# Two 16-head attentions on one core: the even head's weighing moved ahead of the odd head's turns and the last score row

**Profiler page.** How to read it: one execution, slowest core, us unless ns; L and a number is a source line. 1 busy time by engine, 2 the same in 40 slices (tenths; PEclk the granted TensorE clock), 3 DMA queues, 4 the chain that set the end, 5 groups by cost and what they waited for, 6 DMA issues and landing times.

```text
span 2648.8 us, 31646 instructions
## 1 busy us (share of the span) xinstructions
PE 2619.7 (99%) x12415; PEld 2173.7 (82%) x12415; DVE 1027.4 (39%) x1363; ACT 938.4 (35%) x1301; POOL 1211.3 (46%) x620
## 2 busy tenths in 40 slices
PE   8999999999999999999999999999999999999998
PEld 7887888888888788888888888888888878888887
DVE  7986444112254464441122663311114255421212
ACT  4445343222234564432222423322224256322223
POOL 4746444444444554444444444444444455444442
PEclk9999999999999999999999999999999999999999
DMA  5443522233232214222332333323332322333231
GB/s 166 143 159 94 176 64 88 96 103 95 89 103 88 80 48 168 64 88 96 104 99 91 100 99 96 94 98 96 96 101 90 96 80 75 96 100 96 96 96 56
DMA packets 171439, 262.44 MB, mean 99 GB/s; under 512 B 16418, under 2 KB 80346, under 8 KB 170282
## 3 DMA queue, kind: packets, MB, share of 16 engines
q1 hardware_dynamic: 161018, 236.34, 28.0%
q10 hardware_dynamic: 10288, 24.26, 2.6%
HBM read 254.17 MB, written 11.61 MB: 100 GB/s over the span
## 4 chain that ended last, share of the span: by engine, by line
PE 95%; DVE 2%; ACT 1%; POOL 1%; issue 1%; DMA 0%; SPq 0%; DVEq 0%; ACTq 0%
PE ps L927 82%; PE ps L1189 2%; PE ps L1031 2%; PE ps L953 2%; PE ps L1050 2%; PE ps L1147 1%; PE ps L1172 1%; PE ps L1122 1%; PE ps L1093 0%; ACT w_hi L1273 0%; POOL w_lo L738 0%; PE ps L810 0%; PE ps L1154 0%; DVE h_lo L1742 0%; PE ps L1076 0%
## 5 line engine op out<-in xcount | busy, mean ns | idle before, releaser
L738 POOL TENSOR_TENSOR w_lo<-stage,w_hi 128x1024 fp32r<-128x1024 f32 x444 | 1079.3, 2439 | 1265.4 <-ACT w_hi L1273 1265.2
L1273 ACT ACTIVATE w_hi<-stage 128x1024 fp32r<-128x1024 f32 x444 | 462.6, 1055 | 1097.2 <-PE ps L927 1069.1
L927 PE MATMUL ps<-h_hi,w_hi 128*128 128x512 f32 x1848 | 723.7, 392 | 2.0 <-POOL w_lo L738 2.0
L927 PE MATMUL ps<-h_hi,w_lo 128*128 128x512 f32 x1848 | 719.2, 389 | 0.0
L927 PE MATMUL ps<-h_lo,w_hi 128*128 128x512 f32 x1848 | 719.1, 389 | 0.0
L927 PEld LDWEIGHTS ps<-h_hi,w_hi 128*128 128x128 f32 x1848 | 346.9, 188 | 76.1 <-ACT rstd L1277 2.4
L927 PEld LDWEIGHTS ps<-h_lo,w_hi 128*128 128x128 f32 x1848 | 346.9, 188 | 74.0 <-issue 2.4
L927 PEld LDWEIGHTS ps<-h_hi,w_lo 128*128 128x128 f32 x1848 | 346.8, 188 | 72.5
L927 PE MATMUL ps<-mid_hi,w_hi 128*128 128x512 f32 x992 | 386.0, 389 | 1.6 <-POOL w_lo L738 1.6
L927 PE MATMUL ps<-mid_hi,w_lo 128*128 128x512 f32 x992 | 385.9, 389 | 0.0
L927 PE MATMUL ps<-mid_lo,w_hi 128*128 128x512 f32 x992 | 385.9, 389 | 0.0
(11 more groups left out here) (252 smaller groups left out, 2786.1 us busy)
## 6 DMA issues: line engine op xcount, KB each, us to landing
stage<-in_ff_w SPq DMA_DIRECT2D x256, 256.0 KB, 2.9
stage<-in_ffn_w_gate SPq DMA_DIRECT2D x88, 256.0 KB, 2.8
stage<-in_ffn_w_up SPq DMA_DIRECT2D x88, 256.0 KB, 3.0
stage<-in_ffn_w_down SPq DMA_DIRECT2D x88, 256.0 KB, 2.8
stage<-in_conv_pw_w SPq DMA_DIRECT2D x48, 256.0 KB, 3.3
stage<-in_conv_w_in SPq DMA_DIRECT2D x48, 256.0 KB, 2.9
stage<-in_attn_w_qkv SPq DMA_DIRECT2D x48, 256.0 KB, 3.0
stage<-in_mem_wk SPq DMA_DIRECT2D x32, 256.0 KB, 3.0
```

The lines of the kernel that those rows point to most:

```text
L738: pool.tensor_tensor(w_lo[:, slot], stage[:, wo_stage(b, j, after)], w_hi[:, slot].bitcast(F32), ALU.subtract).then_inc(tile_lo, 1)
L927: last = pe.matmul(ps[:, banks[n], 0:width], lhs, mov, start=k == 0 and m == 0, stop=k == 2 * tiles - 1 and m == 2)
L1273: act.activation(w_hi[:, slot], stage[:, wo_stage(b, m, after)], ACT.Copy).then_inc(tile_hi, 1)
```

**Starting point.**

- median of 3 runs: 2650.83 us (2650.61 to 2651.4)
- profiled execution: 2650.61 us, span 2648.8 us
- mean granted clock of TensorE: 0.996 of full
- busy: TensorE, POOL, VectorE, ScalarE: 99%, 46%, 39%, 35%
- fox attention in the trace: about 887 to 991 us
- dil attention in the trace: about 2145 to 2240 us

**Task.**

```python
s = jnp.einsum("bqhd,bkhd->bhqk", qi, k).astype(jnp.float32) * scale
s = s + (ci[..., :, None] - c_bhs[:, :, None, :])
s = jnp.where(mask[None, None], s, -jnp.inf)
p = jax.nn.softmax(s, axis=-1)
return jnp.einsum("bhqk,bkhd->bqhd", p.astype(v.dtype), v)
```

**Change tried.** In both places where a weighing of an odd head is followed by other work before that of the even head, the even head's weighing is put right behind it. In the loop the new round is: score rows 0, 2, 3 of pair p; weighing of pair p - 2, odd, then even; turns of pair p - 1, odd; score row 1 of pair p; turns of pair p - 1, even. Ahead of tile 0 of the output group: weighing of pair 6, odd, then even; then the odd turns of pair 7. All waits inside `weigh`, `turn` and `scores` are as they were, and so are the streams of the other engines.

```diff
@@ -859,8 +859,8 @@
                         else:
                             pe.wait_ge(shifted, a.at("shifted", 2 * TB * heads))
                             weigh(heads - 2, ODD)
+                            weigh(heads - 2, EVEN)
                             turn(heads - 1, ODD)
-                            weigh(heads - 2, EVEN)
                     if j == 1:
                         if after == "mem":
                             turn(heads - 1)
@@ -1218,14 +1218,13 @@
                     scores(p, i)
                 if p >= 2:
                     weigh(p - 2, ODD)
+                    weigh(p - 2, EVEN)
                 if p == 1:
 
                     pe.wait_ge(psum_read, b.at("psum_read"))
                 if p >= 1:
                     turn(p - 1, ODD)
                 scores(p, SCORED[3])
-                if p >= 2:
-                    weigh(p - 2, EVEN)
                 if p >= 1:
                     turn(p - 1, EVEN)
```

**Predicted.** TensorE, busy 2619.7 of 2648.8 us, bounds the kernel, so lost cover ahead of even turns counts in full. Fox 1.79 + 5.05 + 0.22 and dil 1.79 + 6.10 + 0.20 add 15.2 to 2650.8: 2666.0 us, range 2662 to 2671.

**Effect.** Run time went up by 0.52%.

The changed kernel takes 2663.87 us (median of 5 runs, 2663.39 to 2665.21), the kernel before 2650.83 (5 runs, 2647.76 to 2651.4). The ratio is 1.0052, with a 95% interval of 1.0041 to 1.0063: 13.0 us slower. The profiled execution took 2663.87 us, with a span of 2662.1 against 2648.8 us. Lines behind the edit in the loop carry numbers one lower than before (L1735 is the old L1736, L1655 the old L1656), since the edit took out one line.

What follows compares the result with a forecast made beforehand.

Steps and rivals of the forecast that it cites:

- The wait, its place and its releaser: Even turns, each round: wait for VectorE's odd low part until +2.83 us, 0.85 us in fox, 1.06 in dil, 12 times.
- The round: Odd turns to odd turns in the loop: fox 9.36 to 10.37 us (+1.01), dil 8.49 to 9.71 (+1.22).
- the first one's release of 0.15 us: Even turns start 0.15 us after their low part ends; applied to both pieces, giving +2.83 and +3.65 us.
- The ends: Loop's last odd turns to the output group's first tile: fox 10.22 to 10.44 us, 0.22 later; dil 0.2 later.
- the 0.2 us wait: Even weighing at the end of fox: waits 0.2 us for the even low part, until +7.60 after the odd turns.
- the weighing at p = 2: First moved weighing in each attention's loop: the odd turns behind it start 1.79 us later.
- rival 1: Repeated pauses in the rounds bring TensorE's clock down: 2686 us, or 2668 to 2670 with one or two low stretches; 8%.
- rival 2: Even weighing becomes the place of the wait as even copies slip; 9 us more with 1.5 us slip, 2675; 4%.
- rival 3: Banks at the even turns are released earlier than the rows show, so rounds stay full: -1.6 us, 2649.2; 4%.
- rival 4: Clock no longer falls behind the openings: 5.1 us saved on top of the 1.6, 2644 us; 2%.
- three places where TensorE waits: Kernel before: even turns at pair 1 in fox (2.54 us) and dil (2.77), weighing behind fox's last even turns (0.39).
- three waits: Clock fell to 0.66 behind the openings' 2.5 to 2.8 us waits, stayed 1.00 after 1.56 us at 252.

Runs made afterwards that it cites:

- late2_before: Kernel before, with VectorE writing 128 columns of the odd head's first low part twice in both attentions; ratio 0.9999 to before, 2650.21 against 2651.14 us.
- late2_after: Changed kernel with the same second VectorE write of 128 columns as late2_before; ratio 1.0068 to the kernel before, 2667.15 us.
- half_step: Kernel before, with the loop's even weighing moved ahead of the last score row but still behind the odd turns; ratio 1.0001 to before.
- change_proj_late: The change on top of proj_late; ratio 1.0037 to the kernel before, 2660.9 us, 15.2 above proj_late.
- part_weigh: Kernel before, with only 3 of the even weighing's 12 matmuls moved right behind the odd weighing in the loop; ratio 1.0009, 2652.67 against 2650.81 us.
- fox_only: Changed kernel with the old order in all of dil; ratio 1.0021 to the kernel before, 2657.08 against 2651.04 us.
- proj_late: Kernel before, with VectorE's last projection low part behind the odd turns' two low parts in each attention's first round; ratio 0.9980, 2645.71 against 2651.04 us.
- copies_together: Changed kernel with ScalarE's two odd copies next to each other, and VectorE's reciprocal behind both low parts; ratio 1.0047 to the kernel before.

**Why the prediction was right.**

It named 2666.0 us and 2662 to 2671; 2663.87 us came. Its steps:

- The wait, its place and its releaser: as forecast, twelve times. The even turns stand at +2.83 in both attentions, within 0.01 us, with 0.77 and 0.99 us idle. (The forecast's 0.85 and 1.06 count from the start that a following block would have had, the profile's from the last matmul's end.) late2_before and late2_after show that it is this low part and that the old order covered it; half_step shows which pass took the cover away.
- The round: 10.26 and 9.61 us against 10.37 and 9.71. Half of each 0.1 us is the second piece. I gave it the first one's release of 0.15 us. It was 932.36 to 932.50 for the first piece, 0.15, but the second low part ended at 933.17 (932.48 + 0.69) and its turns brought the next score row at 933.81, +4.14 and not +4.19. The other half is the weighing: next to the odd one it takes 939.93 - 938.19 = 1.74 us, not 1.79; the prediction had this saving in its bounds. Ten rounds make 1.0 us.
- The ends: mis-sized. I forecast 10.44 us from the last odd turns of the loop to the tile in fox, 0.22 more than before; it took 10.10. The earlier weighing lets ScalarE's q_hi go as soon as its turn comes, and it started at 974.48, +3.75 after the odd turns at 970.73, where it had been 968.77, +3.97. So the odd weighing waits until +5.21 and not until +5.44, and the even low part ends earlier too (977.26 + 0.69 = 977.95, +7.22 for +7.45). The even weighing started 0.06 us behind it, where I had taken the turns' release of 0.15. So of the 0.2 us wait for it 0.1 is left (978.01 - 975.94 = 2.07 us from weighing to weighing, 1.94 without a wait). dil took 10.11, 0.07 more than before, against 0.2. I had written that ScalarE's counts of the weighings come earlier, and had not followed what that gains. This is 0.5 us of the 15.2.

ScalarE's q_hi in the kernel before, and then the last round in fox, TensorE, ScalarE and VectorE of the changed kernel:

```profile
968.77 0.60 ACT L1664 ACTIVATE q_hi<-ps 128x512 fp32r<-128x512 f32 x1
```

```profile
975.94 0.47 PE L1189 MATMUL ps<-pt_hi,v_hi 128*128 128x512 f32 x1 [1.00 <-DVE q_lo L1735]
...
978.01 0.44 PE L1189 MATMUL ps<-pt_hi,v_hi 128*64 128x512 f32 x1
...
979.79 1.28 PE L1172 MATMUL ps<-ident,prob 128*128 128x128 f32 x10
980.83 0.48 PE L927 MATMUL ps<-q_hi,w_hi 128*128 128x512 f32 x1
974.48 0.59 ACT L1663 ACTIVATE q_hi<-ps 128x512 fp32r<-128x512 f32 x1
977.26 0.69 DVE L1735 TENSOR_TENSOR pt_lo<-ps,pt_hi 128x512 fp32r<-128x512 f32 x1
```

- The sum: 15.2 forecast, 6.15 + 7.38 = 13.5 in the two attentions, 13.3 in the span and 13.0 in the medians. 1.0 of the miss is the rounds, 0.5 the ends; the rest of 0.2 is rounding and the weighing at p = 2 (1.75 for 1.79).
- The rivals. The clock (rival 1): 1.00 in the rounds of the changed kernel, and in those of change_proj_late. The Trainium skill (TensorE: Matmul & The Clock Gate, "A second HAM failure mode: psum-queue depth-cycling") tells of a bf16 kernel in which short, frequent pauses between groups of matmuls made the clock swing. This float32 kernel doesn't do so with pauses of 0.77 to 1.32 us (the longest in late2_after) once in 9.6 to 10.5 us; shorter or more frequent pauses weren't tried. The second wait at the weighing (rival 2): none in the waits view in the rounds. Not slower (rival 3): the copies came no earlier than their rows said, ScalarE's slack grew and bought nothing. Faster by the clock (rival 4): the low stretches of the openings were there again.
- What it read wrong and what cost nothing: it named three places where TensorE waits in the kernel before. There are three more, 0.4 us for q_lo behind dil's even turns and 0.3 us for VectorE's row statistics in each opening. The change leaves the two 0.3 us waits as they were.

**What to carry to other kernels.**

When an order looks arbitrary, ask of each block what it hides: here the weighing was the cover over a copy out of banks that the next block overwrites. Read the time from the writer's start to the release of the banks that the next block needs first (2.83 us here), and compare it with the work that the order puts in between. Up to that threshold work could be moved at almost no cost (part_weigh). Beyond it the shortfall is paid in each round: 0.77 and 0.99 us of wait in the changed kernel, and 0.24 and 0.22 us more a round for a copy that came 0.33 us later (late2_after). The gain was where the trace already showed a wait: moving one VectorE instruction behind the ones that TensorE waited for gave 5 us, 2.0 of them in waits.

**What was not expected of the hardware.**

The low clock behind an opening isn't settled by the length of the wait ahead of it. After 2.54 to 2.87 us in fox it fell in all nine traces, and after 2.77 to 3.09 us in dil in eight of nine; but in fox_only dil's opening waited 2.77 us and the window stayed at 1.00, and in fox 1.41 us were followed by 1.00 in proj_late and by a fall in change_proj_late. The window around that wait and behind it in fox_only:

```profile
2160.00:2185.00 25.00, 21.94 (x163) 17.66 (x164) 20.60 (x62) 18.24 (x49) 15.37 (x21) 1.00 0.18 55
```

In my prediction, and in the expectation of proj_late, I drew from three waits that short ones leave the clock alone; these runs show that one execution each can't carry it. What decides stays open. A low stretch costs 1.7 to 3.4 us, an estimate from the windows' clocks, so differences of that size between single traces were read from the rounds, not from the spans.

The first turn starts 0.15 us after the end of the low part that it waits for. The second piece cost 0.10 us in all (+4.14 for the next score row against +4.04 without any second wait, 2.83 + 1.21 in copies_together); its low part ended at +3.50, when the seventh turn would have been due at +3.49, so those turns went on some 0.1 us behind it (an estimate from these numbers). The even weighing at the end of each attention started 0.06 us (fox) and 0.05 us (dil) behind its low part. So one release time doesn't fit all three.
